# Gathering the tokens of routed experts for two experts at a time, in a loop over four pairs

### What does this kernel compute?

```python
D_MODEL, SEQ, D_FF, N_EXPERTS, TOP_K = 1024, 256, 2816, 8, 2

def swiglu(u, w1, w3, w2):
    return (jax.nn.silu(u @ w1) * (u @ w3)) @ w2

def moe_swiglu(xf, router, w1, w3, w2):
    logits = xf @ router
    top_v, top_i = lax.top_k(logits, TOP_K)
    gates = jax.nn.softmax(top_v, axis=-1)
...
    # tokens are sorted by expert into blocks xb of one expert each
    yb = lax.map(expert_block, (xb, blk_e)).reshape(cap, dm)   # swiglu(xblk, w1[e], w3[e], w2[e])
    return jnp.zeros_like(xf).at[tok_buf].add(yb * gate_buf[:, None])
```

### Which lines change?

The loop's body becomes two experts, written out one after the other (`x` is 0 or 1), and turns four times. `xe_hi` and `xe_lo` hold the gathered tokens of two experts. One product of the gather now has 256 moving columns, the `pick` columns of two neighbouring experts; a bank fill holds two blocks of 128 features for both experts, so a pair has eight fills. They are made only in the second expert of a turn, fills 0 to 3 behind unit 29 and fills 4 to 7 behind unit 30, where the transposes `T 5` also use bank 5. The gather ahead of the loop is made of eight fills in banks 4 to 7, and the last turn gathers two experts of zeros where it gathered one.

```diff
+NEXT_FILLS = {NEXT_AT: range(4), NEXT_AT + 1: range(4, 8)}
...
-    for i in range(4):
-        f.add(f"gather {i}", 4 + i)
+    for i in range(8):
+        f.add(f"gather {i}", 4 + i % 4)
     f.add("gslot", 3)
     for i in range(4):
         f.add(f"PT {i}", i)
     before, u = list(f.n), ORDINAL[UNIT_AT["moe"]]
-    for j, (m, c, h) in enumerate(EXPERT_UNITS):
-        last = j + 1 == UPE or EXPERT_UNITS[j + 1][:2] != (m, c)
-        if m != "w2" and last:
-            f.add(f"{m} {c}", 2 * (c % 2) + (m == "w3"), u + j)
-        if j == UPE - 1:
-            f.add("y 0", 6, u + j)
-            f.add("y 1", 7, u + j)
-        if j == BACK_AT:
-            for i in range(4):
-                f.add(f"back {i}", 4 + i)
-        if j in T_AT:
-            f.add(f"T {T_AT[j]}", 4 + T_AT[j] % 2)
-        if j == NEXT_AT:
-            for i in range(4):
-                f.add(f"next {i}", (5, 4, 0, 1)[i])
-    per["expert"] = f.repeat(before, NE)
+    for x in range(2):
+        for j, (m, c, h) in enumerate(EXPERT_UNITS):
+            last = j + 1 == UPE or EXPERT_UNITS[j + 1][:2] != (m, c)
+            if m != "w2" and last:
+                f.add(f"{m} {x} {c}", 2 * (c % 2) + (m == "w3"), u + UPE * x + j)
+            if j == UPE - 1:
+                f.add(f"y {x} 0", 6, u + UPE * x + j)
+                f.add(f"y {x} 1", 7, u + UPE * x + j)
+            if j == BACK_AT:
+                for i in range(4):
+                    f.add(f"back {x} {i}", 4 + i)
+            if j in T_AT:
+                f.add(f"T {x} {T_AT[j]}", 4 + T_AT[j] % 2)
+            for i in NEXT_FILLS.get(j, []) if x else []:
+                f.add(f"next {i}", (5, 4, 0, 1)[i % 4])
+    per["pair"] = f.repeat(before, NE // 2)
...
-            pick = sb("pick", [P, 2, NE + 1, P], f32r)
+            pick = sb("pick", [P, 2, NE + 2, P], f32r)
...
-            xe_hi = sb("xe_hi", [P, KT, P], f32r)
-            xe_lo = sb("xe_lo", [P, KT, P], f32r)
+            xe_hi = sb("xe_hi", [P, 2, KT, P], f32r)
+            xe_lo = sb("xe_lo", [P, 2, KT, P], f32r)
...
-                copy(xe_hi[:, 2 * i:2 * i + 4, :], ps[:, :].rearrange("p (k s) -> p k s", k=4)
+                copy(xe_hi[:, :, i:i + 2, :], ps[:, :].rearrange("p (k x s) -> p x k s", k=2, x=2)
...
-                        if j == NEXT_AT:
-                            for i in (0, 2):
+                        for i in NEXT_FILLS.get(j, []) if x else []:
+                            if i % 2 == 0:
...
+                with t.loop(NE // 2, {**unit_loops("pair", fill_loops("pair")), y_hi_ready: 2}, NE // 2):
+                    expert(0)
+                    expert(1)
...
-                nc.vector.tensor_copy(xe_lo[:, 2 * i - 2:2 * i + 2, :], ps[:, :].rearrange("p (k s) -> p k s", k=4)
+                nc.vector.tensor_copy(xe_lo[:, :, i - 1:i + 1, :], ps[:, :].rearrange("p (k x s) -> p x k s", k=2, x=2)
...
-                TTn(pick[:, :, 0, :], cols("iota").unsqueeze(1).broadcast_to([P, 2, P]),
-                    wide(slot_of[:, :, 0], P, [P, 2, P]), ALU.is_equal).then_inc(pick_ready, 1)
                 for tt in range(2):
-                    last = TTn(pick[:, tt, 1:NE, :], cols("iota").unsqueeze(1).broadcast_to([P, NE - 1, P]),
-                               wide(slot_of[:, tt, 1:NE], P, [P, NE - 1, P]), ALU.is_equal)
+                    last = TTn(pick[:, tt, 0:2, :], cols("iota").unsqueeze(1).broadcast_to([P, 2, P]),
+                               wide(slot_of[:, tt, 0:2], P, [P, 2, P]), ALU.is_equal)
                 last.then_inc(pick_ready, 1)
-                for i in (1, 3):
+                for tt in range(2):
+                    last = TTn(pick[:, tt, 2:NE, :], cols("iota").unsqueeze(1).broadcast_to([P, NE - 2, P]),
+                               wide(slot_of[:, tt, 2:NE], P, [P, NE - 2, P]), ALU.is_equal)
+                last.then_inc(pick_ready, 1)
+                for i in range(1, 8, 2):
...
-            def gather(names, e):
-
-                for i in range(4):
-                    src = (utok_hi, utok_lo)[i % 2]
-                    pe.wait_ge(*t.free(names[i]))
-                    ps = bank_of(names[i])
-                    for j in range(4):
-                        kt = 4 * (i // 2) + j
-                        for tt in range(2):
-                            last = mm(ps[:, j * P:j * P + P], src[:, tt, kt * P:kt * P + P],
-                                      pick[:, tt, ds(e, 1), :].rearrange("p a s -> p (a s)") if not isinstance(e, int)
-                                      else pick[:, tt, e, :], start=tt == 0, stop=tt == 1)
-                    last.then_inc(full_of(names[i]), 1)
+            def gather(name, i, e):
+
+                src = (utok_hi, utok_lo)[i % 2]
+                pe.wait_ge(*t.free(name))
+                ps = bank_of(name)
+                for j in range(2):
+                    kt = 2 * (i // 2) + j
+                    for tt in range(2):
+                        last = mm(ps[:, 256 * j:256 * j + 256], src[:, tt, kt * P:kt * P + P],
+                                  pick[:, tt, e, :].rearrange("p a s -> p (a s)"), start=tt == 0, stop=tt == 1)
+                last.then_inc(full_of(name), 1)
...
-                gather([f"gather {i}" for i in range(4)], 0)
+                for i in range(8):
+                    gather(f"gather {i}", i, slice(0, 2))
...
-                    pe.wait_ge(*t.read(f"gather {i}"))
+                    pe.wait_ge(*t.read(f"gather {4 + i}"))
...
-                            if j == UPE - 1:
-                                for i in (2, 3, 1):
+                                pe.wait_ge(*t.read(f"T {x} {c}"))
+                            if j == UPE - 1 and x:
+                                for i in (4, 5, 6, 7):
                                     pe.wait_ge(*t.read(f"next {i}"))
...
-                            gather([f"next {i}" for i in range(4)], e + 1)
+                            last.then_inc(full_of(f"T {x} {c_t}"), 1)
+                        for i in NEXT_FILLS.get(j, []) if x else []:
+                            gather(f"next {i}", i, ds(e + 1, 2))
+
+                with t.loop(NE // 2, unit_loops("pair", fill_loops("pair")), NE // 2) as i_pair:
+                    for x in range(2):
+                        expert(x, i_pair * 2 + x)
```

More of the change, by code:

```diff
@@ L499, in read @@
                 b, n = FILLS.at[name][:2]
-                return bank_read[b], self.at(bank_read[b], n + later_turns * FILLS_PER["expert"][b])
+                return bank_read[b], self.at(bank_read[b], n + later_turns * FILLS_PER["pair"][b])
             def free(self, name):
@@ L554, in backbone @@
         outputs = [scan_steps(), [s for s in scan_steps() if s[0] < 2]]
-        UNIT_LOOP = {"expert": UPE, "pass": NE * UPE}
+        UNIT_LOOP = {"pair": 2 * UPE, "pass": NE * UPE}
         def unit_loops(kind, extra=None):
@@ L849, in gathered @@
                 ps = bank_of(name)
-                copy(xe_hi[:, 2 * i:2 * i + 4, :], ps[:, :].rearrange("p (k s) -> p k s", k=4)
+                copy(xe_hi[:, :, i:i + 2, :], ps[:, :].rearrange("p (k x s) -> p x k s", k=2, x=2)
                      ).then_inc(read_of(name), 1)
             with t.loop(passes, {**unit_loops("pass", fill_loops("pass")), y_hi_ready: NE}, 1) as i_pass:
-                for i in (0, 2):
+                for i in range(0, 8, 2):
                     gathered(f"gather {i}", i)
@@ L860, in _, with expert @@
                          ).then_inc(read_of(f"PT {i}"), 1)
-                with t.loop(NE, {**unit_loops("expert", fill_loops("expert")), y_hi_ready: 1}, NE) as e:
+                def expert(x):
                     for j, (m, c, part) in enumerate(EXPERT_UNITS):
-                        split(ahead[0] + j)
+                        split(ahead[0] + UPE * x + j)
                         last = j + 1 == UPE or EXPERT_UNITS[j + 1][:2] != (m, c)
                         if m == "w1" and last:
-                            act.wait_ge(*t.full(f"w1 {c}"))
-                            ps, w = bank_of(f"w1 {c}"), CHUNKS[c]
+                            act.wait_ge(*t.full(f"w1 {x} {c}"))
+                            ps, w = bank_of(f"w1 {x} {c}"), CHUNKS[c]
                             if c >= 2:
-                                act.wait_ge(*t.read(f"w3 {c - 2}"))
+                                act.wait_ge(*t.read(f"w3 {x} {c - 2}"))
                             nc.scalar.activation(sil[:, c % 2, 0:w], ps[:, 0:w], ACT.Silu
-                                                 ).then_inc(read_of(f"w1 {c}"), 1)
+                                                 ).then_inc(read_of(f"w1 {x} {c}"), 1)
                         if j in T_AT:
@@ L874, in _ @@
                             n_t = CHUNKS[c_t] // P
-                            act.wait_ge(*t.full(f"T {c_t}"))
-                            ps = bank_of(f"T {c_t}")
+                            act.wait_ge(*t.full(f"T {x} {c_t}"))
+                            ps = bank_of(f"T {x} {c_t}")
```

(117 more changed lines are left out.)

### Where does the old version spend its time?

One profiled execution on the slowest core, in us unless ns is written; L12 is line 12 of the kernel. 1 busy time (PEld: TensorE's weight loads), 2 busy tenths in 40 slices (PEclk: granted clock), 3 DMA queues, 4 the chain that ended last, 5 costly groups with the idle time before them and its releaser, 6 DMA issues.

```text
span 1834.9 us, 25782 instructions
## 1 busy us (share of the span) xinstructions
PE 1725.9 (94%) x8576; PEld 1417.1 (77%) x8576; DVE 1334.0 (73%) x1825; ACT 973.1 (53%) x1240; POOL 15.0 (1%) x20
## 2 busy tenths in 40 slices
PE   6689998989999998999887999999999999999997
PEld 3456887878888887888777887888878888878876
DVE  3566457567666653476465998999888989889987
ACT  4343235332222222352354777777777787777775
POOL 0000000000000000000100000000000000000000
PEclk7799999989999999989997999999999999999998
DMA  6356220326555553342230998989899999999995
GB/s 268 115 174 212 95 70 1 115 83 205 183 177 180 185 180 117 113 138 92 69 104 28 342 357 314 369 316 369 310 346 327 352 355 336 356 312 363 316 339 196
DMA packets 111231, 407.43 MB, mean 222 GB/s; under 512 B 12353, under 2 KB 12353, under 8 KB 111041
## 3 DMA queue, kind: packets, MB, share of 16 engines
q1 hardware_dynamic: 111168, 406.59, 63.1%
HBM read 405.49 MB, written 1.05 MB: 222 GB/s over the span
## 4 chain that ended last, share of the span: by engine, by line
PE 69%; DVE 10%; DMA 10%; issue 5%; ACT 5%; DVEq 1%; ACTq 0%; SPq 0%; POOL 0%
PE bank L1433 20%; PE bank L1435 19%; PE bank L1434 19%; DMA raw<-stream 10%; DVE wlo L908 6%; ACT whi L624 3%; PE bank L1834 2%; PE bank L1451 2%; PE bank L1478 1%; DVE h L1361 1%; PE bank L1500 1%; PE bank L1565 1%; PE bank L1922 1%; PE bank L1699 1%; ACT L624 0%
## 5 line engine op out<-in xcount | busy, mean ns | idle before, releaser
L624 ACT ACTIVATE whi<-raw 128x1024 fp32r<-128x1024 f32 x712 | 735.2, 1057 | 463.9 <-PE bank L1435 273.7
L908 DVE TENSOR_TENSOR wlo<-raw,whi 128x1024 fp32r<-128x1024 f32 x712 | 846.5, 1222 | 146.9 <-ACT whi L624 132.5
L1433 PE MATMUL bank<-whi,xe_hi 128*128 128x512 f32 (+1 forms) x768 | 294.3, 383 | 8.0 <-DVE wlo L908 8.0
L1433 PE MATMUL bank<-u_hi,whi 128*128 128x512 f32 (+1 forms) x672 | 253.2, 377 | 39.1 <-DVE wlo L908 19.1
L1435 PE MATMUL bank<-whi,xe_lo 128*128 128x512 f32 (+1 forms) x768 | 287.5, 374 | 0.0
L1434 PE MATMUL bank<-wlo,xe_hi 128*128 128x512 f32 (+1 forms) x768 | 286.5, 373 | 0.0
L1434 PE MATMUL bank<-u_lo,whi 128*128 128x512 f32 (+1 forms) x672 | 250.0, 372 | 0.0
L1435 PE MATMUL bank<-u_hi,wlo 128*128 128x512 f32 (+1 forms) x672 | 249.8, 372 | 0.0
L1433 PEld LDWEIGHTS bank<-u_hi,whi 128*128 128x128 f32 x672 | 131.1, 195 | 63.5 <-DVE wlo L908 26.1
L1433 PEld LDWEIGHTS bank<-whi,xe_hi 128*128 128x128 f32 x768 | 144.7, 188 | 43.3 <-DVE wlo L908 19.5
L1435 PEld LDWEIGHTS bank<-whi,xe_lo 128*128 128x128 f32 x768 | 144.4, 188 | 27.4
(11 more groups left out here) (229 smaller groups left out, 1934.7 us busy)
## 6 DMA issues: line engine op xcount, KB each, us to landing
raw<-stream SPq DMA_DIRECT2D x768, 512.0 KB, 5.7
h<-tokens SPq DMA_DIRECT2D x1, 2048.0 KB, 13.8
out<-result SPq DMA_DIRECT2D x2, 512.0 KB, 2.6
par<-params SPq DMA_DIRECT2D x1, 721.5 KB, 4.1
```

What stands on the lines that cost most here:

```text
L624: nc.scalar.activation(whi[n % SLOTS][:, c], raw[n % SLOTS][:, c], ACT.Copy).then_inc(hi_ready, 1)
L908: TTn(wlo[n % SLOTS][:, c], raw[n % SLOTS][:, c], whi[n % SLOTS][:, c].bitcast(f32), ALU.subtract).then_inc(lo_ready, 1)
L1433: mm(dst, a_hi, b_hi, start=start, stop=False)
```

### How fast was the old version?

| what | value |
|---|---|
| time, median of 3 runs | 1836.34 us (1835.36 to 1841.95) |
| the profiled execution's own time | 1836.7 us |
| span of the profiled execution | 1834.9 us |
| TensorE (PE) busy | 1725.9 us, 94% |
| VectorE (DVE) busy | 1334.0 us, 73% |
| ScalarE (ACT) busy | 973.1 us, 53% |
| read from HBM | 405.49 MB, mean 222 GB/s |
| chain that ended last | PE 69%, DVE 10%, DMA 10%, issue 5%, ACT 5% |

### Faster or slower?

The kernel now needs 0.95% more time.

The changed kernel takes 1857.33 us (median, 1855.91 to 1858.76), beside 1839.14 us for the kernel before in the same rounds: a ratio of 1.0095, 95% interval 1.006 to 1.013. It is 18 us slower, where 1833 us was forecast.

The account below looks back on a forecast made before the run. TensorE was taken to set the pace, the weight stream just behind. 12.8 us removed less 7.5 added gives 5; the stream takes back some 2, leaving 3 us, or 1833 us, between 1824 and 1842.

Parts of the forecast that it names:

- the loop turns half as often: Expert loop: half as many turns back, which TensorE hardly notices; no time was put on it.
- The strongest way to a slower kernel: Last chunk's bank wait holds ScalarE and VectorE, splits come late, 3 us more a pair: 1845 us; >0.5% slower: 0.10.
- The gather's wait: Gather's second half behind the last chunk's transposes: TensorE waits for copy and subtraction, 1.3 us a pair, 5 us in all.
- The gather's saving: One 256-column gather for two experts takes 3.84 us instead of 7.04: 3.2 us a pair, 12.8 us in four.
- The start: Ahead of the loop, eight fills through four banks: four wait for copies and VectorE's comparisons, about 2.5 us added.

### Why was the prediction wrong?

The forecast was 1833 us, between 1824 and 1842; the kernel took 1857.33 us against 1839.14 us before, ratio 1.0095 (1.006 to 1.013).

**The main cause.** The loop's body, two experts instead of one, no longer stays in the engines and is fetched anew in every turn. Between 1100 and 1800 us the kernel before fetched nothing on the instruction queues, the changed one 49 packets. Behind each of its three turns back VectorE stood still for 3.9 to 5.7 us (0.8 us before), and each time it went on 1.8 us after a packet of code had started; TensorE stood for up to 2.3 us. Since VectorE's split is what frees the slots of the weight stream, the DMAs fell to 12% busy in the 5 us behind the first turn, and a stream that is 94 to 97% busy elsewhere can't catch up. With two experts in the body but every gather as before, the kernel took 1860.36 us, ratio 1.0087 (1.0064 to 1.011); with the pair kernel written out, so that nothing jumps back, 1842.14 us, ratio 0.9995 (0.9967 to 1.0022). What the turns cost depends on the pair of kernels compared: 16 us for doubling the body alone (0.87% of 1842), 18 us by the changed and the written-out kernel (1.00%), 23 us by the looped and the written-out kernel with the old gather (1860.36 less 1837.62). That is 5 to 8 us for each of the three turns.

**The step that failed.** The prediction said that the loop turns half as often, "which TensorE hardly notices". It counted turns and not what a turn costs once the body has doubled, and it looked at TensorE, where VectorE has the longer gap and stops the stream; a turn cost 5 to 8 us of the kernel. The strongest way to a slower kernel that it named, splits held back behind the unfinished gather for 1845 us, was not the cause either: with the old gathers, where nothing waits behind a gather of a pair, the loss is the same.

**The gather's wait.** It said that the second half of the gather must wait for the copies of the last chunk's transposes, 1.3 us a pair, 5 us in all. The mechanism was right and the size too small: in the changed kernel TensorE stood 1.7 to 2.4 us there in each pair, 7.4 us in all. With that half put ahead of the transposes in the written-out kernel, all waits at the gather fell from 9.8 to 2.4 us and the kernel from 1842.14 to 1830.85 us. Some 8 us of those 11.3 are the wait's: the profiled executions take 843.1 and 834.8 us from the first expert's products to the end, and nearly all else of their difference lies ahead of the gather, where the two kernels are the same. The sum had taken the copy and the subtraction alone. The trace of the written-out kernel, at one such place, shows what stands in front of them (start us, us, what):

```profile
1397.97 2.35 DVE L927 TENSOR_TENSOR wlo<-raw,whi 128x1024 fp32r<-128x1024 f32 x2
1398.66 0.38 PE L1947 MATMUL bank<-par,hid 128*128 128x128 f32 x2
1399.08 0.38 ACT L649 ACTIVATE hT_hi<-bank 128x256 fp32r<-128x256 f32 x1 [1.01 <-PE bank L1947]
...
1400.24 0.42 DVE L1429 TENSOR_TENSOR hT_lo<-bank,hT_hi 128x256 fp32r<-128x256 f32 x1
1400.71 0.50 PE L1858 MATMUL bank<-pick,utok_hi 128*128 128x256 f32 x2 [1.67 <-DVE hT_lo L1429]
```

ScalarE's copy ended at 1399.46 us, but VectorE was in two splits of weights until 1400.2 us, and only then came the subtraction for which TensorE stood 1.67 us. The wait for VectorE, which works in program order, lasted here until what it had in front was done.

**The gather's saving.** It said that 32 products of 256 columns for two experts save 12.8 us, of which the weight stream takes back some 2. Written out and without the wait, the kernel with the pair's gather took 6.8 us less than the one with the old gathers (1830.85 against 1837.62). But in the profiled executions of the two 4.1 us of that lie between the start of the gather ahead of the loop and the first expert's products, and from there to the end both take 834.8 us. So the direction was right, and within the loop the stream took back not some 2 of the 12.8 us but, as far as one execution of each can show, all. In the changed kernel the first expert took 99.50 us without a gather, with the DMAs busy 96% of it; before, it took 98.90 us with one.

**The start.** It added 2.5 us ahead of the loop, for eight fills through four banks. The first expert's products began at 996.4 us instead of 1000.4 us, with the gather starting at 986.8 and 986.9 us: 4 us sooner, not 2.5 us later. None of the eight fills had to wait for a bank's copy, and the clock gave 4 us back. Windows of the kernel before and then of the changed one:

```profile
992.00:996.00 4.00, 4.00 (x21) 4.00 (x21) 0.77 (x2) 0.60 (x1) 0.00 (x0) 0.50 0.02 4
```

```profile
992.00:996.00 4.00, 4.00 (x38) 4.00 (x37) 1.64 (x4) 1.33 (x4) 0.00 (x0) 1.00 0.02 4
```

The granted clock was 0.50 (1.2 GHz) before and 1.00 (2.4 GHz) after, and 38 matmuls went through in 4 us instead of 21. At the low clock a product took 0.21 us in both gathers, whether of 128 or of 256 columns. The Trainium skill's page "TensorE: Matmul & The Clock Gate", in "Part 1: The HAM clock gate", says that the low clock is the resting state and that activity of TensorE releases it. The runs agree, and they differ by the gather: the three kernels with the 256-column gather reached the full clock by 996 us or within that window (0.79 in one that started 1.7 us later), and the three with the 128-column gather, the kernel before among them, were still at 0.50 between 996 and 1000 us.

**The sum, redone.** By the ratios of the runs, the turns make +1.00% (1.0095 changed, 0.9995 written out), the wait +0.69% (0.9926 without it), the gather -0.44% (0.997 with the old one) and -0.30% is for writing out the old kernel itself. They add up to the 0.95% of the change by the way they are taken, so their sum proves nothing; the intervals behind the gather's term overlap, and the last term is only just clear of its own. The profiled executions divide the time otherwise (us):

| kernel | start of the gather ahead of the loop | from there to the first expert's products | from those to the end |
|---|---|---|---|
| before | 986.9 | 13.6 | 834.5 |
| changed | 986.8 | 9.6 | 857.9 |
| two experts in the body, old gathers | 987.1 | 13.6 | 857.5 |
| changed, written out | 988.5 | 9.6 | 843.1 |
| the same, without the wait | 984.7 | 9.5 | 834.8 |
| old gathers, written out | 988.6 | 13.6 | 834.8 |

Behind the first products the change loses 23.4 us, doubling the body alone 23.0 us, and writing out the kernel with old gathers gives 22.7 us back: the turns are enough for the whole loss, and writing out by itself gains nothing here (834.5 before, 834.8 written out). The wait costs 8.3 us where the pair kernel is written out, but in the loop the kernel with it is only 0.4 us behind the one with the old gathers. The looped pair kernel with the gather's second half ahead of the transposes was not run, so what the wait costs inside the loop stays open. Each row is one execution, and the kernel before varied by 17 us over 21 runs, so differences of a few us in it are not certain.

### What carries over to other kernels?

Before a loop's body is made longer, look at the instruction queues in the trace: if nothing is fetched while the loop runs, its code is held, and a longer body may lose that at once, as it did here on two instruction queues. Written out code was fetched here at no measurable cost, so the choice is between a body that fits and no loop at all. Price a stop of an engine by what it feeds: 4 to 6 us of VectorE went with 5 to 8 us of the kernel in each turn, though it has 11% of idle time (busy 90.3 of 102.0 us), since it frees the buffers of a stream that has next to none.

### What was not expected of the hardware?

- A loop body of about 1090 TensorE records turned with no instruction fetched in 700 us; one of about 2100 had 49 packets of code in the same time, a gap of VectorE of 3.9 to 5.7 us behind each turn and one of TensorE of 2.3 us behind the first. VectorE had only some 385 records in that body.
- In all six gaps of VectorE behind a turn, three in the changed kernel and three in the looped one with two experts in the body and the old gathers, it went on 1.8 us after a packet of code had started.
- The same amount of code fetched in a straight line, 45 packets in 700 us, cost nothing that can be measured: ratio 0.9995 for the written-out pair kernel.
- Ahead of the loop, 32 products of 256 columns took 6.2 to 6.4 us and 32 of 128 columns 7.1 us, and the granted clock rose from 0.50 to 1.00 within the first (at about 992 us in the changed kernel) and not within the second. At 0.50 the products of both widths took 0.21 us.
